# Splits, waits and one branch in other places: a bundle of reorderings in a two-block transformer kernel on one core

### Which function is being tuned?

```python
x = first_block(...)    # layer A: HGRN2 (gated linear recurrence), layer B: stick-breaking attention;
                        # each with 4-head memory attention, then post_norm, hier_moe, post_norm
x = second_block(...)   # layer C: forget-gate attention, post_norm, gated conv FFN, post_norm, gated p_2
# hier_moe: top-1 of 4 groups, then top-2 of 4 experts in it
h = silu(einsum('td,edf->tef', xf, w_gate)) * einsum('td,edf->tef', xf, w_up)
y = einsum('tef,efd->td', h * gates[:, :, None], w_down)
# forget-gate attention, 16 heads of 64; c is the running sum of log_sigmoid(f)
s = q @ k.T * scale + c[query] - c[key]; pr = softmax(causal(s)); o = pr @ v
```

### What does the change do?

No product, no rounding and no split is added or removed. What changes is where they stand:

- TensorE turns p behind the whole of `finish_projection(2)`, and p's parts go to chunks 6 and 7 of `mt_hi`/`mt_lo`.
- TensorE does `gather(0)` ahead of the `If`, not in its branches.
- The sums c are turned behind C_K0's products, not in their middle. VectorE copies C_K0 ahead of the low part of `c_rows`, and with three halves ahead, so it first splits half C_QK+4. C_K1 to C_K3 are copied with three halves ahead too, so the split that followed each copy now precedes it.
- norm(0), norm(2) and norm(4) have no `upto`; what it split, and the half split ahead of block 0 in layers 1 and 2, is split in `ready(1)`.
- ScalarE in `experts`: the table load for Silu and `round_to(base + 3)` stand behind the two exponentials of the routing and ahead of `gather(0)`. (In layer 0 that half has been rounded already.)
- In a group: silu(2) and hidden(2) stand ahead of h_round(1) and h_rest(1); ScalarE rounds half 12 behind h_round(3); VectorE splits halves 12 and 13 ahead of the rest of y for q = 1 too, and `place` stands ahead of h_rest(2).
- In the attention ScalarE does `fox_probs(u)` ahead of `fox_pt(u-1)`.

```diff
@@ TensorE
                     project_chunks(layer, O_ROWS[layer][1], 1, (j,))
-                    if layer == 2 and j == 0:
-                        pe.wait_ge(p_in, 16)
-                        turn(SETS["p"], mixed, 0, n=2)
...
+                gather(0)
                 with pe.If(load > FAST_LIMIT):
-                    gather(0)
                     pe.wait_ge(s["perm_out"], 1)
...
                 with pe.Else():
                     for i in range(PAIRS):
-                        gather(i)
+                        if i:
+                            gather(i)
                         gates_of(i)
...
-            def turn_sums(share):
-
-                if share != 0.5:
-                    return
-                pe.wait_ge(sem("c_out"), 1)
-                for b in range(TB):
-                    last = pe.transpose(psum[:, 6, P * b:P * b + P], c_c[:, b, :], ident[:])
-                last.then_inc(sem("c_turned"), 1)
-
-            fm_half("C_K0", xt_hi, xt_lo, None, turn_sums)
+            fm_half("C_K0", xt_hi, xt_lo)
+            pe.wait_ge(sem("c_out"), 1)
+            for b in range(TB):
+                last = pe.transpose(psum[:, 6, P * b:P * b + P], c_c[:, b, :], ident[:])
+            last.then_inc(sem("c_turned"), 1)
             pe.wait_ge(sem("c_split"), 2)
...
             finish_projection(2)
+            pe.wait_ge(p_in, 16)
+            turn(SETS["p"], mixed, 0, n=2)
             turn_block(SETS["L4"], 4, 0)
@@ ScalarE
-                round_to(base + 3)
                 act.wait_ge(sem("group_log"), layer + 1)
                 fn(rt[:, 40:48], rt[:, 40:48], ACT.Exp).then_inc(sem("group_exp"), 1)
                 act.wait_ge(sem("expert_log"), layer + 1)
                 fn(rt[:, 104:112], rt[:, 104:112], ACT.Exp).then_inc(sem("expert_exp"), 1)
+                act.preload_act_table_set("silu_and_others")
+                round_to(base + 3)
                 act.wait_ge(sem("placed"), layer + 1)
...
                     h_round(0)
-                    rnd(9)
+                    silu(2)
                     h_round(1)
-                    silu(2)
                     silu(3)
                     h_round(2)
-                    rnd(PER_G + 1)
+                    rnd(12)
                     h_round(3)
                     rnd(PER_G + 2)
...
                 gather(0)
-                act.preload_act_table_set("silu_and_others")
...
+                if u < 8:
+                    fox_probs(u)
                 if 1 <= u <= 8:
                     fox_pt(u - 1)
-                if u < 8:
-                    fox_probs(u)
@@ VectorE
-                    split_to(h + ((4, 6), (5, 5), (5, 5))[layer][b])
+                    split_to(h + (4 if b == 0 else (7, 6, 6)[layer]))
...
                     h_rest(0)
-                    spl(8)
+                    hidden(2)
                     h_rest(1)
-                    hidden(2)
                     hidden(3)
+                    if q and not dense and i == 0:
+                        place(layer, 1)
                     h_rest(2)
-                    if q and not dense and i == 0:
-                        place(layer, 1)
+                    spl(12)
                     h_rest(3)
-                    spl(PER_G + (1 if q else 2))
+                    spl(PER_G + min(2, START if q else 3))
...
-            norm(0, ALPHA, projected(0), then=SETS["L0"], upto=AT["E0"] + 2)
+            norm(0, ALPHA, projected(0), then=SETS["L0"])
...
-            norm(2, ALPHA, projected(1), then=SETS["L2"], upto=AT["E1"] + 2)
+            norm(2, ALPHA, projected(1), then=SETS["L2"])
...
-            split_to(AT["C_QK"] + 4)
+            copy_unit("C_K0", pair(c_k, 0), 1)
             dve.wait_ge(sem("c_split"), 1)
             rest(c_rows[32:48, 0:P], psum[32:48, 6, 0:P], c_rows[32:48, 0:P])
             rest(c_rows[32:48, P:384], psum[32:48, 6, 0:T], c_rows[32:48, P:384]).then_inc(sem("c_split"), 1)
-            copy_unit("C_K0", pair(c_k, 0), 1, ahead=2)
...
                 if u in (1, 3, 5):
-                    copy_unit(C_FILL[u], pair(c_k, u // 2 + 1), 1, ahead=2)
-                if u < 7:
+                    copy_unit(C_FILL[u], pair(c_k, u // 2 + 1), 1)
+                elif u < 7:
                     split_to(AT["C_QK"] + 2 + u + 4 if u < 6 else AT["O2"] + 4)
-            norm(4, ALPHA_2, projected(2), then=SETS["L4"], upto=AT["UP"] + 1)
+            norm(4, ALPHA_2, projected(2), then=SETS["L4"])
             split_to(AT["UP"] + 3)
```

More of the change, by code:

```diff
@@ L1342, in _ @@
             for b in range(TB):
-                row_block(AT["PP"], b, mt_hi[:, 0:2, :], mt_lo[:, 0:2, :], 4, True, True)
+                row_block(AT["PP"], b, mt_hi[:, 6:8, :], mt_lo[:, 6:8, :], 4, True, True)
             turn_block(SETS["L4"], 4, 1)
@@ L1410, in split_set @@
                 act.wait_ge(tr_done, s + 1)
-                dst, c0 = (mt_hi, 4 * (s - 2)) if s in (2, 3) else (mt_hi, 0) if s == SETS["p"] else (xt_hi, 4 * (s % 2))
+                dst, c0 = (mt_hi, 4 * (s - 2)) if s in (2, 3) else (mt_hi, 6) if s == SETS["p"] else (xt_hi, 4 * (s % 2))
                 fn(dst[:, c0:c0 + n, :].rearrange("p k t -> p (k t)"),
@@ L1835, in split_to, with used @@
                     done[0] += 1
-            def used(h, ahead=AHEAD):
-                split_to(h + 1 + ahead)
+            def used(h):
+                split_to(h + 1 + AHEAD)
                 dve.wait_ge(half_used, h + 1)
@@ L1849, in split_set @@
                 elif s == SETS["p"]:
-                    hi, lo, c0 = mt_hi, mt_lo, 0
+                    hi, lo, c0 = mt_hi, mt_lo, 6
                 else:
@@ L1862, in split_block, with copy_unit @@
                         .then_inc(tr_lo, 1)
-            def copy_unit(name, dst, bank, scale=None, ahead=AHEAD):
-                used(UNITS[name][0] + UNITS[name][1] - 1, ahead)
+            def copy_unit(name, dst, bank, scale=None):
+                used(UNITS[name][0] + UNITS[name][1] - 1)
                 src = psum[:, bank, 0:dst.free_size()]
@@ L2263, in group @@
                     h_rest(0)
-                    spl(8)
+                    hidden(2)
                     h_rest(1)
-                    hidden(2)
                     hidden(3)
-                    h_rest(2)
                     if q and not dense and i == 0:
                         place(layer, 1)
+                    h_rest(2)
+                    spl(12)
                     h_rest(3)
-                    spl(PER_G + (1 if q else 2))
+                    spl(PER_G + min(2, START if q else 3))
                     if not dense:
```

### Where does the old version spend its time?

The page is one execution under the profiler, slowest core; times in us unless marked ns, Lnnn a source line. Parts: engine busy times, 40 slices in busy tenths (PEclk is TensorE's granted clock), DMA queues, the critical chain, the costliest instruction groups (busy, mean ns, idle before and its releaser), DMA issues.

```text
span 1017.9 us, 15179 instructions
## 1 busy us (share of the span) xinstructions
PE 974.3 (96%) x5898; PEld 844.7 (83%) x5898; DVE 715.7 (70%) x865; ACT 548.3 (54%) x603; POOL 28.0 (3%) x65
## 2 busy tenths in 40 slices
PE   8989999899999999998899999999998999999987
PEld 7978988788788788877788888689976999998876
DVE  4688877788798874628689789845655766565574
ACT  4665644377677644554577677434552454454431
POOL 5000010000000000000000000000000000000000
PEclk9999999999999999999999999999999999999999
DMA  9643326199899944422399799646307755555611
GB/s 317 207 162 129 125 74 203 57 330 364 298 312 358 361 157 151 150 84 82 107 353 357 256 335 373 246 142 190 125 1 238 225 189 165 190 181 170 244 42 42
DMA packets 151700, 205.86 MB, mean 202 GB/s; under 512 B 6736, under 2 KB 122960, under 8 KB 151632
## 3 DMA queue, kind: packets, MB, share of 16 engines
q1 hardware_dynamic: 150768, 204.24, 59.7%
q10 hardware_dynamic: 864, 0.70, 0.2%
HBM read 203.86 MB, written 1.05 MB: 201 GB/s over the span
## 4 chain that ended last, share of the span: by engine, by line
PE 75%; DVE 10%; ACT 5%; DMA 5%; issue 3%; SPq 1%; POOL 0%; DVEq 0%; ACTq 0%
PE psum L599 73%; DVE w_lo L1826 4%; DMA raw<-in_w_up 3%; ACT w_hi L1392 2%; DVE xt_lo L1843 1%; ACT xt_hi L1392 1%; ACT arena L1392 1%; DMA x_res<-in_x 1%; DMA raw<-in_ffn_w_up 1%; DVE stats L2074 1%; PE psum L704 1%; DVE x_res L2092 1%; ACT mt_hi L1392 1%; PE psum L1039 1%; DVE x_res L2069 0%
## 5 line engine op out<-in xcount | busy, mean ns | idle before, releaser
L1826 DVE TENSOR_TENSOR w_lo<-raw,w_hi 128x2048 fp32r<-128x2048 f32 x184 | 418.2, 2287 | 72.5 <-ACT w_hi L1392 68.6
L1392 ACT ACTIVATE w_hi<-raw 128x2048 fp32r<-128x2048 f32 (+1 forms) x186 | 354.1, 1906 | 126.3 <-PE psum L599 56.9
L599 PE MATMUL psum<-xt_hi,w_hi 128*128 128x256 f32 x704 | 201.2, 286 | 2.1 <-DVEq L2472 1.4
L599 PE MATMUL psum<-xt_hi,w_lo 128*128 128x256 f32 x704 | 199.4, 283 | 0.0
L599 PE MATMUL psum<-xt_lo,w_hi 128*128 128x256 f32 x704 | 199.4, 283 | 0.0
L599 PE MATMUL psum<-w_hi,xt_hi 128*128 128x512 f32 (+1 forms) x432 | 170.7, 395 | 4.7 <-DVE xt_lo L1843 4.3
L599 PE MATMUL psum<-w_hi,xt_lo 128*128 128x512 f32 (+1 forms) x432 | 167.6, 388 | 0.0
L599 PE MATMUL psum<-w_lo,xt_hi 128*128 128x512 f32 (+1 forms) x432 | 167.2, 387 | 0.0
L599 PEld LDWEIGHTS psum<-xt_hi,w_hi 128*128 128x128 f32 x704 | 135.4, 192 | 3.3 <-issue 3.3
L599 PEld LDWEIGHTS psum<-xt_hi,w_lo 128*128 128x128 f32 x704 | 135.5, 192 | 0.0
L599 PEld LDWEIGHTS psum<-xt_lo,w_hi 128*128 128x128 f32 x704 | 135.3, 192 | 0.0
(11 more groups left out here) (246 smaller groups left out, 1200.9 us busy)
## 6 DMA issues: line engine op xcount, KB each, us to landing
raw<-in_w_gate SPq DMA_DIRECT2D x64, 512.0 KB, 5.2
raw<-in_w_up SPq DMA_DIRECT2D x64, 512.0 KB, 6.5
raw<-in_w_down SPq DMA_DIRECT2D x64, 512.0 KB, 5.6
raw<-in_ffn_w_up SPq DMA_DIRECT2D x44, 512.0 KB, 4.6
raw<-in_a_w_in SPq DMA_DIRECT2D x26, 512.0 KB, 6.4
raw<-in_attn_w_in SPq DMA_DIRECT2D x24, 512.0 KB, 5.9
raw<-in_ffn_w_down SPq DMA_DIRECT2D x22, 512.0 KB, 4.4
raw<-in_w_o SPq DMA_DIRECT2D x16, 512.0 KB, 4.5
```

The costliest lines, as they stand in the source:

```text
L599: return pe.matmul(o, l, r, start=start, stop=stop, skip_group_check=skip)
L1392: return act.activation(o, i, f, **kw)
L1826: return dve.tensor_tensor(w_half(h, w_lo), w_half(h, raw), w_half(h, w_hi).bitcast(F32), ALU.subtract).then_inc(lo_split, 1)
```

### How long did it take before?

| | |
|---|---|
| Time, median of 3 runs | 1019.97 us (1019.63 to 1021.45) |
| The profiled execution | 1019.63 us, its span 1017.9 us |
| TensorE busy | 974.3 us, 96% (weight loads beside it 844.7 us, 83%) |
| VectorE, ScalarE, GpSimd busy | 715.7 us (70%), 548.3 us (54%), 28.0 us (3%) |
| Splits of halves (line 1826) | 184, 418.2 us, 2287 ns each |
| Roundings of halves (line 1392) | 186, 354.1 us, 1906 ns each |
| Mean granted clock of TensorE | 0.991 |
| HBM read | 203.86 MB |

### What was predicted before the run?

TensorE was taken to bound the kernel, balanced with DMA in the expert stage. Norms +7.4, gather -2.4, groups +6.1 and attention +12.2 sum to +23.3 on 1019.6, giving 1043 us, range 1035 to 1051.

### What happened to the run time?

Change in run time: +3.0%.

| | before | after |
|---|---|---|
| Time, median | 1020.54 us (4 runs, 1019.63 to 1021.45) | 1050.29 us (4 runs, 1048.77 to 1054.45) |
| The profiled execution, its span | 1019.63, 1017.9 us | 1050.39, 1048.7 us |
| Mean granted clock | 0.991 | 0.980 |
| TensorE busy | 974.3 us | 982.3 us |
| HBM read | 203.86 MB | 203.86 MB |

The ratio is 1.0298, with a 95% interval of 1.0265 to 1.0332: slower by 27 to 34 us. The forecast was 1043, with a range of 1035 to 1051; the time lies at the upper end of the range, 7 above the sum. Two of the four runs (1051.6 and 1054.45) lie beyond it, so that the median stayed inside is partly luck.

The account below looks back on a forecast made before the run.

Parts of the forecast that it names:

- norm(0), norm(2): Splits put ahead of block 1's addition delay it: +1.0 in norm(0) and +4.6 in norm(2).
- gather(0): Gather ahead of the branch, which then runs behind the second half's release: gains 1.4 in layer 0, 1.0 in layer 1.
- groups: New order in the expert groups: +4.5 for h_rest(1), +3.4 for y and place, -1.8 at layers' ends; +6.1, bounds 3.5 and 9.
- C_K0: Start of the attention: TensorE waits 6.2 instead of 0.88, +5.3, and low clock behind that wait, +1.2.
- copies, last turn: Attention: splits delay the copies of C_K1 to C_K3, +4.7; fox_pt(6) stands behind fox_probs(7), +1.0.
- the clock stays low in several of the new waits: Rival: the granted clock stays low in several new waits, giving 1048 us; 5 in 100.
- a branch as long that stands bare: Sign of being wrong: TensorE's branch at the gather takes as long but is no longer covered by other work.
- h_rest(1): Middle of a group: VectorE's h_rest(1) comes late for gate_up(3), +4.5 over eight groups, between 3.0 and 6.4.
- DMA starves: Rival, expert stage: half 12's later split frees half 16's slot late, up to +19, +15 expected, 1058 us; 12 in 100.
- The end of a group: Late rounding and splits delay y and the scatter, +3.4 with place; the earlier last split gains 0.9 per layer, -1.8.
- Not slower: Rival: the branch, its wait and low clock vanish, with 1.8 at layers' ends; 7.9 gained, 1012 us; 4 in 100.
- the branch isn't what holds gather(0): Rival: something other than TensorE's compare-and-branch holds gather(0) back, giving 1045 us; 4 in 100.

Follow-up runs that it names:

- experiment 10: Kernel before with only C_K1 to C_K3 copied with three halves ahead and fox_probs(u) ahead of fox_pt(u-1): ratio 1.0058, +5.9 us.
- experiment 4: Kernel before with only the whole new order inside the expert groups, on ScalarE and VectorE: ratio 1.0091, +9.3 us.
- 12: The whole change run once more against more runs of the kernel before: ratio 1.0269, +27.5 us.
- experiment 3: Kernel before with only TensorE's gather(0) ahead of its If, ScalarE's order kept: ratio 0.9943, -5.8 us, 1018.42 us at the median.
- 1: Kernel before with only the edits of norm(0) and norm(2), no upto and the split taken into ready(1): ratio 1.0059, +6.0 us.
- experiment 8: Kernel before with only the C_K0 edits, sums turned behind its products and VectorE's copy ahead of c_rows' low parts: ratio 1.0052, +5.3 us.
- experiment 9: Kernel before with the C_K0 edits plus 22 products of zeros filling TensorE's wait for c_split: ratio 1.0042, +4.3 us.

### Why the prediction came out as it did

Direction and range held, and so did most places and sizes of the new waits. The sum was low, and the term that was mis-sized most is the clock; the end of a group was the other. Of the 7 us between sum and time some 3 are not the change's: the sum starts from 1019.6, and the kernel before took 1022.6 on average.

| term | forecast | part alone | of it low clock, at most |
|---|---|---|---|
| norm(0), norm(2) | +5.6 | +6.0 | 2.8 |
| gather(0) | -2.4 | -0.9 | 1.2 |
| groups | +6.1 | +9.3 | 0.6 |
| C_K0 | +6.5 (1.2 of it clock) | +5.3 | 0.7 |
| copies, last turn | +5.7 | +5.9 | -0.4 |
| norm(4) | +1.8 | +0.4 | 1.5 |
| whole | +23.3 (1.2 clock) | +27.5 | 9.8 |

- **Clock: the step that failed.** I priced a low clock behind one new wait, at 1.2, and left the others out. Without it my sum is 22.1, against 19.0 of waits and work in the whole; the low clock is up to 9.8, against 1.2. It is an upper bound, since a part of each stretch lies in a wait, where it costs nothing, and the waits are underrated by as much. The rival "the clock stays low in several of the new waits" (1048) was the one nearest to the result and should have had far more than 5 in 100: the earlier trace rows had shown the fall behind a wait, and the change made a dozen waits longer. Part by part the split is rough, and the parts' shares (6.4 together) do not reach the whole's.
- **The same from the profiles.** These part the two more closely. TensorE is idle for 43.6 us of the span before and for 66.4 and 66.0 in the two traces of the whole change: 22.8 and 22.4 more, where I had 22.1. The same 5898 products keep it busy for 974.3 us before and for 982.3 and 985.9 after, 8.0 and 11.6 longer, and that is what the low clock cost. The waits met my sum partly by luck: with the whole group order alone the idle time grows by 8.2, where I had 6.1. One trace alone is good to some 2 us: in that of experiment 10 TensorE is 2.3 late before it reaches the first edit.
- **Norms.** As forecast: the splits stand ahead of the additions, and the shift is passed on.
- **Gather.** The branch did go behind the release of the second half, and its end did release the gate products, as forecast for layer 1. The 1.4 of layer 0 did not come: in the part's own trace and in that of after there is one more stretch of 0.50 from 200 on, right behind the wait of 1.2 to 1.4 ahead of the gate products, and the gain is gone. One of my signs of being wrong, a branch as long that stands bare, is half there in layer 1 of after: TensorE is idle for 2.12 and 1.35 around the gather, as long as the 2.95 and 0.56 before.
- **h_rest(1).** Forecast 4.5, measured 3.7 alone. With the whole group order the waits sum to 5.7, and in after they move to the second groups. In the window from 232 to 240 DMA's share is 0.78 after, 0.79 with the whole group order, 1.00 and 1.01 with either half of it, 1.10 before. I read this as both halves together leaving DMA short of free slots, which no run tests. It would be the rival "DMA starves", in the size of 1 or 2 us, not 15; as a time it isn't shown, since 3.7 + 6.9 is not under 9.3. Over the groups of a layer DMA's share falls from 0.99 and 0.98 to 0.95 and 0.96, no more than the same bytes over a stage 3 or 4% longer make, so this sign of being wrong did not come.
```profile
232.00:240.00 8.00, 8.00 (x37) 6.64 (x36) 7.22 (x5) 7.12 (x6) 0.00 (x0) 1.00 0.78 242
```
- **The end of a group.** Forecast +3.4 for the second groups and -1.8 for the layers' ends, measured +6.9. The wait of 1.5 at the second groups came true with the whole order (1.51 and 1.56); with the end alone it is 0.90 in both layers. At the layers' ends I named the gain behind the scatter and left out that the same split delays the scatter itself, by some 2, and what the clock does behind such a wait. From gate_up(3) of a layer's last group to the next turn it is 22.5 and 23.3 us in the kernel before. In the new order it is 22.4 or 22.5 in the three cases in which the clock stayed 1.00 (both of experiment 4, one of 12): a gain of 0.1 in layer 0 and 0.8 in layer 1, where I had 0.9 in each. It is 23.9 to 24.7 in the seven in which it fell: a loss of 0.7 to 2.1. At the 18 layer ends of the other nine traces, with the old order, it fell at none.
- **place()** ahead of h_rest(2) I took at 0.3. It is four operations, 1.11 us, and with the end alone down(2) waits 0.96 behind it in each layer.
- **Attention.** The sizes held. The +1.0 for the turn of the last unit did not show: behind a wait of 1.24 at the unit before, the delay was back at 28.8.
- **The other rivals.** "Not slower" fell with norm(2) and C_K0, "the branch isn't what holds gather(0)" with experiment 3, in which the wait of 2.95 went with the branch moved.
- **Slips in the working.** The terms for the second groups, twice 1.5 and 0.3, make 3.3, not 3.4, and a half of 128 x 2048 floats takes 3.0 us at 348 GB/s, not 2.9. Neither changes the forecast by more than 0.1.

### What carries over to other kernels?

Where an edit takes a task out from between A and B, it goes ahead of something: price both sides of the new place, above all at the last round of a loop, where other work follows. A bundle hides its best part: here TensorE's half of the gather's hoist measured -5.8 us alone (-8.1 to -3.7), up to half of it clock. And on TensorE a new wait is priced with the low clock that may follow it, every wait, not the longest one; look at the mean clock of many executions to see it, since one trace shows one draw.

### What did the runs show of the chip?

- **The clock's place is not fixed by the program.** Stretches at 0.50 began behind waits of 2.0 to 2.5 us at 7 of 10 layer ends and not at the other 3, which had waits of 2.10 to 2.13. The stretch at 12 in the kernel before is absent in 4 of the 12 experiments (1, 3, 8 and 10), and experiment 9 has one at 61 that experiment 8 has not, though both do the same work up to there. The page "TensorE: Matmul & The Clock Gate" of the Trainium skill (Part 1) says that the monitor behind the clock runs on its own time and is not reset by a kernel; that the same wait meets a fall in one execution and not in another agrees with it.
- **The spread.** The kernel before ran from 1018 to 1027 us over 74 runs in these comparisons. Its first three lay within 1.8 us, too few to show this spread or to call a difference of 0.2%.
- **The branch.** On TensorE the compare-and-branch of the `If` took 3.29 to 3.88 us in each of the 14 traces, wherever it stood. It is not the instruction as such: five later ones of TensorE took 0.08 to 0.24 us in every trace (from 816 to 909 in the kernel before), and those of ScalarE and VectorE at the same `If` 0.05 to 0.07. The page "Runtime: NRT & Kernel Launch" of the Trainium skill (Instruction fetch mechanics) says that a taken branch to instructions not yet fetched forces a fetch before the engine goes on; no run here shows what the time is spent on.
